# Twelve places for the first round's expert weights, the last in two corners; first gathers from h; FOX pieces in another order

**Profiler page.** How to read it: one execution, slowest core, us unless ns; L and a number is a source line. 1 busy time by engine, 2 the same in 40 slices (tenths; PEclk the granted TensorE clock), 3 DMA queues, 4 the chain that set the end, 5 groups by cost and what they waited for, 6 DMA issues and landing times.

```text
span 1203.7 us, 14325 instructions
## 1 busy us (share of the span) xinstructions
PE 863.8 (72%) x5889; PEld 480.5 (40%) x5889; DVE 305.4 (25%) x691; ACT 159.6 (13%) x350; POOL 81.0 (7%) x145
## 2 busy tenths in 40 slices
PE   8999986646473837388999989975564656565556
PEld 8886632212131303035899954531212221222122
DVE  6684420101010101010576662420101010100102
ACT  1353210000000000000311272100000000000002
POOL 2000049000000000000000000081000000000000
PEclk9999998877887869789899999997978787788879
DMA  9955799999999999999964435899999999999996
GB/s 335 292 214 230 314 408 426 429 428 428 428 429 430 427 429 429 428 427 405 387 223 162 189 140 210 328 426 426 429 428 429 427 427 430 429 429 428 427 420 239
DMA packets 66790, 444.41 MB, mean 369 GB/s; under 512 B 11753, under 2 KB 11761, under 8 KB 46258
## 3 DMA queue, kind: packets, MB, share of 16 engines
q1 hardware_dynamic: 66226, 443.67, 89.8%
q10 hardware_dynamic: 512, 0.02, 0.0%
HBM read 442.60 MB, written 1.05 MB: 369 GB/s over the span
## 4 chain that ended last, share of the span: by engine, by line
DMA 47%; PE 46%; DVE 2%; SPq 2%; issue 1%; ACT 1%; DVEq 0%
DMA ring<-in_expert_w_down_dram 17%; DMA ring<-in_expert_w_up_dram 16%; DMA ring<-in_expert_w_gate_dram 14%; PE ps L1116 10%; PE ps L896 8%; PE ps L1147 7%; PE ps L892 6%; PE ps L908 5%; PE ps L1101 2%; SPq L580 2%; PE ps L1085 1%; PE ps L824 1%; PE ps L1165 1%; PE ps L831 1%; PE ps L1286 1%
## 5 line engine op out<-in xcount | busy, mean ns | idle before, releaser
L1116 PE MATMUL ps<-ring,xT 128*32 128x512 f32 x1792 | 228.1, 667 | 163.2 <-DMA ring<-in_expert_w_up_dram 147.2
L1147 PE MATMUL ps<-ring,xT 128*32 128x512 f32 x992 | 135.7, 701 | 110.5 <-DMA ring<-in_expert_w_down_dram 107.8
L1116 PEld LDWEIGHTS ps<-ring,xT 128*32 128x32 f32 x1792 | 63.0, 121 | 317.9 <-issue 274.6
L2019 DVE TENSOR_TENSOR h<-h,ps 128x512 f32<-128x512 f32 x64 | 44.0, 687 | 295.5 <-PE ps L1165 295.5
L2006 DVE TENSOR_TENSOR xT<-xT,ps 128x512 f32<-128x512 f32 x16 | 11.0, 688 | 415.5 <-PE ps L1116 394.8
L1147 PEld LDWEIGHTS ps<-ring,xT 128*32 128x32 f32 x992 | 35.5, 127 | 195.5 <-issue 162.2
L1085 PE MATMUL ps<-area,xn 128*128 128x128 f32 x512 | 64.9, 288 | 25.1 <-DVE area L1982 16.5
L1085 PEld LDWEIGHTS ps<-area,xn 128*128 128x128 f32 x512 | 61.8, 201 | 38.2 <-DVE h L2019 21.2
L896 PE MATMUL ps<-ring 128*128 128x128 f32 x512 | 62.6, 280 | 0.8 <-DVE ring L1629 0.8
L896 PEld LDWEIGHTS ps<-ring 128*128 128x128 f32 x512 | 61.2, 197 | 1.5 <-issue 1.2
L1165 PE MATMUL ps<-xT,rstd_bc 128*128 128x512 f32 x128 | 59.6, 607 | 1.4 <-ACT xT L1439 1.4
(11 more groups left out here) (267 smaller groups left out, 851.5 us busy)
## 6 DMA issues: line engine op xcount, KB each, us to landing
ring<-in_expert_w_gate_dram SPq DMA_DIRECT2D x62, 2048.0 KB, 19.4
ring<-in_expert_w_up_dram SPq DMA_DIRECT2D x62, 2048.0 KB, 20.3
ring<-in_expert_w_down_dram SPq DMA_DIRECT2D x60, 2048.0 KB, 21.6
ring<-in_gla_w_in_dram SPq DMA_DIRECT2D x5, 2048.0 KB, 15.1
ring<-in_kv_w_dram SPq DMA_DIRECT2D x4, 2048.0 KB, 19.8
ring<-in_fox_w_in_dram SPq DMA_DIRECT2D x4, 2048.0 KB, 19.6
ring<-in_gla_w_out_dram SPq DMA_DIRECT2D x2, 2048.0 KB, 11.9
area<-in_expert_w_gate_dram SPq DMA_DIRECT2D x2, 2048.0 KB, 10.9
```

What stands on the lines that cost most here:

```text
L1116: mm = pe.matmul(PS[quarter(j), a, :], xgT[:, c, quarter(j)], ws[j][:, c, :], start=(c == 0), stop=(c == DC - 1))
L1147: mm = pe.matmul(PS[quarter(j), 2 + half, :], hidT[:, f, quarter(j)], w, start=(f == 0), stop=(f == FC - 1))
L2019: v.tensor_tensor(hs, hs, PS[:, b, :], ALU.add).then_inc(ph.h_added, 1)
```

**Starting point.**

| | before |
|---|---|
| median of 3 runs | 1204.45 us |
| the profiled execution's own time | 1205.48 us |
| its span | 1203.7 us |
| PE / DVE / ACT busy | 863.8 / 305.4 / 159.6 us |
| mean granted TensorE clock | 0.878 |
| read from HBM | 442.60 MB |

**Task.**

```python
for layer in range(2):
    if layer == 0:
        h = h + gla_mixer(rmsnorm(h, gla_norm), w_in, w_a2, b_a, out_norm, w_out)
    else:
        k, v, c = shared_kv(h, kv_norm, kv_w, kv_b_f)      # [1024, 2 * 1024 + 16]
        h = h + fox_mixer(rmsnorm(h, fox_norm), k, v, c, fox_w_in, fox_w_out)
    h = h + hier_moe(rmsnorm(h, ffn_norm[layer]), ...)
return rmsnorm(h, final_norm)

def fox_mixer(x, k, v, c, w_in, w_out):
    q, og = split(x @ w_in)                                # two halves of 1024
    return (forgetting_attention(q, k, v, c) * sigmoid(og)) @ w_out

# experts: top-1 group, top-2 experts in it; for each expert e
hb = silu(xb @ w_gate[e]) * (xb @ w_up[e])                 # w_gate, w_up: [1024, 512]
y  = hb @ w_down[e]                                        # w_down: [512, 1024]
```

**Modification.** Piece 11 of each layer's first round gets a place of its own, in two corners of 8 KB for each partition: xn and a new tile `nook`. It is sent in two halves once the squares of the mixer's result are taken, and the next round's first piece takes the ring place that piece 0 left. `nook` also holds the small tiles that stood alone before (lower, aT, wa, wa2, out_gain, z_f, rstd_d and others). As xn holds weights in the first round, that round gathers straight from h, and the roots are multiplied into the selection; the scaling of x to xn follows the first round's down products. In FOX the order is K0, K1, v0, v1, q0, g0, g1, and q1 is multiplied in the plain form, half ahead of the attention loop and half at its step 3; its heads are written apart by VectorE as they leave PSUM, where ScalarE copied them before. The last three products and additions of g1 and the four sigmoids stand ahead of the loop. At the start there are 6 products that keep TensorE awake and not 12, and the first product waits for one turned block of x only. The product A1 of av1 and the first combination of layer 0's last round are moved.

The diff, cut to its core:

```diff
@@ -53,21 +53,20 @@
 GLA_PIECES, FOX_PIECES = 9, 12
-ANNEX = (6, 7, 10)
+ANNEX = (6, 7, 10, 11)
 RING_FILLS = ROUNDS * PIECES - len(ANNEX)
...
 GLA_AT = {"aq": 0, "ak": 1, "av0": 2, "av1": 3, "ar0": 4, "ar1": 5, "y0": 7, "y1": 8}
-FOX_AT = {"K0": 1, "K1": 2, "v0": 3, "v1": 4, "q0": 5, "q1": 6, "g0": 7, "g1": 9, "y0": 10, "y1": 11}
+FOX_AT = {"K0": 1, "K1": 2, "v0": 3, "v1": 4, "q0": 5, "g0": 6, "g1": 7, "q1": 9, "y0": 10, "y1": 11}
 SUMS_HOME = 6
 NO_PIECE = (SUMS_HOME, FOX_BASE, FOX_BASE + 8)
-assert all(n % RING == SUMS_HOME for n in NO_PIECE)
 GLA_ORDER = ["aq", "ak", "av0", "av1", "ar0", "ar1"]
 FILL = {n: GLA_AT[n] for n in GLA_ORDER}
-FOX_ORDER = ["K0", "K1", "v0", "v1", "q0", "q1", "g0", "g1"]
+FOX_ORDER = ["K0", "K1", "v0", "v1", "q0", "g0", "g1"]
 FILL.update({n: FOX_BASE + FOX_AT[n] for n in FOX_ORDER})
@@ -205,7 +204,7 @@
-WAKE = {"start": 12, "router": 16, "down": 8, "gather": 6}
+WAKE = {"start": 6, "router": 16, "down": 8, "gather": 6}
 PAIRED = (4, 5, 7, 4)
@@ -363,13 +358,15 @@
         ovb = sb("ovb", [P, EXTRA])
-        annex = [carve(SLOT * i, SLOT) for i in range(len(ANNEX))]
+        annex = [carve(SLOT * i, SLOT) for i in range(len(ANNEX) - 1)]
+        corners = [s.rearrange("p (j n) -> p j n", j=JB) for s in (xflat, nook[:])]
         final_g = carve(0, D)
...
         landed = [sem(f"landed{s}") for s in range(RING)]
-        annex_landed = [sem(f"annex_landed{i}") for i in range(len(ANNEX))]
+        annex_landed = [sem(f"annex_landed{i}") for i in range(len(ANNEX) - 1)]
         bank_full = [sem(f"bank_full{b}") for b in range(8)]
@@ -566,6 +563,12 @@
             def expert_piece(ph, rd, k, held=None):
+                if rd.first and k == PIECES - 1 and not ph.overflow:
+                    sp.wait_ge(sem("squared"), (TC, 2 * TC + 1)[ph.layer])
+                    four = part_of_four(ph.layer, rd.times(JB), k)
+                    for half, dst in enumerate(corners):
+                        sp.dma_start(dst, four[:, :, half * HALF:(half + 1) * HALF]).then_inc(sem("half_landed"), 16)
+                    return
                 dst, arrived, _ = ph.home(rd, k)
@@ -599,10 +602,9 @@
                         n = k - in_annex(k)
-                        if n < RING:
-                            await_used(ph.base + n - RING)
-                        else:
-                            await_left(ph, first, n - RING)
+                        await_used(ph.base + n - RING)
+                    elif k == PIECES - 1:
+                        pass
                     elif k == ANNEX[2]:
@@ -687,8 +689,8 @@
             for n, w, n0 in (("K0", kv_w, 0), ("K1", kv_w, HALF), ("v0", kv_w, D), ("v1", kv_w, D + HALF),
-                             ("q0", fox_w_in[0], 0), ("q1", fox_w_in[0], HALF), ("g0", fox_w_in[0], D),
-                             ("g1", fox_w_in[0], D + HALF)):
+                             ("q0", fox_w_in[0], 0), ("g0", fox_w_in[0], D), ("g1", fox_w_in[0], D + HALF),
+                             ("q1", fox_w_in[0], HALF)):
                 cols(FOX_BASE + FOX_AT[n], w, n0)
@@ -926,12 +924,13 @@
             stay_awake(PS[:, 4, :], WAKE["start"])
-            await_evacuated(pe, *[f"g_{x}" for x in X_JOBS])
-            def between(i, j):
-                product(j, "A1")
+            await_evacuated(pe, "g_xT00")
+            def between(i, j, begun=False):
+                if not begun:
+                    product(j, "A1")
                 product(i, "C1")
@@ -1078,11 +1078,11 @@
                 def gather(rd, c):
-                    b = PS[:, 4 + c // 4, (c % 4) * P:(c % 4 + 1) * P]
+                    b, rows = PS[:, 4 + c // 4, (c % 4) * P:(c % 4 + 1) * P], xn
                     if rd.split:
-                        b = PS[:, PAIRED[c // 2], (c % 2) * P:(c % 2 + 1) * P]
+                        b, rows = PS[:, PAIRED[c // 2], (c % 2) * P:(c % 2 + 1) * P], h8
                     for t in range(TC):
-                        mm = pe.matmul(b, xn[:, t, c, :], sel[:, t, :], start=(t == 0), stop=(t == TC - 1))
+                        mm = pe.matmul(b, rows[:, t, c, :], sel[:, t, :], start=(t == 0), stop=(t == TC - 1))
                     return mm
@@ -1120,7 +1120,11 @@
                     ws = []
+                    in_corners = rd.first and not ph.overflow
                     for f in range(FC):
+                        if in_corners and f == FC - 1:
+                            ws.append((None, sem("half_landed"), 48 * ph.layer + 32))
+                            continue
                         home, arrived, value = ph.home(rd, 8 + f)
@@ -1137,13 +1141,17 @@
                                 if half == 0:
-                                    pe.wait_ge(sem("half_landed"), 16 * (ph.layer + 1))
+                                    pe.wait_ge(sem("half_landed"), 48 * (ph.layer + 1))
                                 else:
-                                    pe.wait_ge(ph.y_ready, at_round(ph.number(rd), 2, 1))
-                                    combine(0, SUMMED[0] if ph.layer == 0 else 4)
+                                    if ph.layer == 1:
+                                        pe.wait_ge(ph.y_ready, at_round(ph.number(rd), 2, 1))
+                                        combine(0, 4)
                                     pe.wait_ge(*ws[f][1:])
                             for j in range(JB):
-                                w = ws[f][0][:, j, n] if rd.split_down else ws[j][:, f, n]
+                                if in_corners and f == FC - 1:
+                                    w = corners[half][:, j, :]
+                                else:
+                                    w = ws[f][0][:, j, n] if rd.split_down else ws[j][:, f, n]
                                 mm = pe.matmul(PS[quarter(j), 2 + half, :], hidT[:, f, quarter(j)], w,
@@ -1207,6 +1215,8 @@
                         return
+                    pe.wait_ge(ph.y_ready, at_round(r, 2, 1))
+                    combine(0, SUMMED[0])
                     pe.wait_ge(ph.y_ready, at_round(r, 2, 2))
@@ -1256,18 +1266,22 @@
                 between(i, j)
+            down_cols(["f_q2"], FOX_BASE + FOX_AT["q1"], foxT)
+            for n in range(3):
+                product(FOX_ORDER[-1], f"C{n + 1}")
             pe.wait_ge(sem("c_row"), 16 * FH)
+            pe.wait_ge(sem("finished"), 9)
             gated_f = [gT_f[:, c, :] for c in range(DC)]
             for i in range(FH + 4):
+                if i == EARLY:
+                    down_cols(["f_q3"], FOX_BASE + FOX_AT["q1"], foxT, 1)
                 if i < FH:
-                    if i % 8 == 0:
-                        pe.wait_ge(sem("finished"), 9 + i // 8)
+                    if i == 8:
+                        await_evacuated(pe, "f_q2", "f_q3")
                     b = fill(f"f_s{i}")
...
                     full(pe.matmul(b[:, P:3 * P], q_f[:, i, P:T], k_f[:, i, :], start=True, stop=True), f"f_s{i}")
-                if i < EARLY:
-                    product(FOX_ORDER[-1], f"C{i + 1}")
                 if 3 <= i <= FH + 2:
@@ -1488,10 +1502,12 @@
             def gate_f(i):
-                act.wait_ge(sem("scaled"), 7 + i // 2)
+                act.wait_ge(sem("scaled"), 6 + i // 2)
                 gs = gT_f[:, 2 * i:2 * i + 2, :]
                 a.activation(gs, gs, ACT.Sigmoid).then_inc(sem("gate_done"), 1)
+            for i in range(4):
+                gate_f(i)
             for i in range(FH + 2):
@@ -1499,9 +1515,6 @@
                     ins.then_inc(sem("exp_done"), 1)
-                if i == EARLY:
-                    for n in range(4):
-                        gate_f(n)
                 if i >= 2:
@@ -1587,13 +1590,13 @@
                 freed(take_half(f"m{l}", 0, 0, xT, (1, 4)[l]), f"m{l}_xT00")
-                scale(f"m{l}", 0)
+                inverse(f"m{l}", 0)
                 add(1, 1)
...
                 mean(1)
-                scale(f"m{l}", 1)
+                inverse(f"m{l}", 1)
             class Sums:
@@ -1978,10 +1981,15 @@
                     dve.wait_ge(ph.wsel_turned, r)
+                    early = rd.first and not ph.overflow
                     for t in range(TC):
-                        ins = v.tensor_tensor(sel4[:, t], s_bc,
+                        ins = v.tensor_tensor((wsel4 if early else sel4)[:, t], s_bc,
                                               place[:, t, cols].unsqueeze(2).to_broadcast([P, JB, SLOTS]),
                                               ALU.is_equal)
+                    if early:
+                        step(ins)
+                        for t in range(TC):
+                            ins = v.tensor_scalar(sel[:, t, :], wsel[:, t, :], stat[:, 2, t:t + 1], None, ALU.mult)
                     ins.then_inc(ph.sel_ready, 1)
@@ -2004,6 +2012,11 @@
                     v.tensor_tensor(hid, silu_g, PS[:, 1, :], ALU.mult).then_inc(ph.hid_ready, 1)
+                    if early:
+                        dve.wait_ge(ph.y_full, at_round(r, 2, 2))
```

(83 more changed lines are left out.)

**Effect.** The kernel needs nearly the same time, 0.46% less.

The changed kernel takes 1198.80 us, the median of 6 runs (1197.03 to 1200.71), against 1204.52 us of before on the same chip: ratio 0.9954, 95% interval 0.9941 to 0.9967. That is 5.7 us less, where 13.4 us less had been forecast. The span of the profiled run is 1197.2 us.

A forecast was written before the change was run, and what follows sets the result against it. Weight transfers were taken to bound the expert rounds and TensorE the two mixers. The sum was 1204.4 - 8.4 (place) - 4 (FOX) - 1 (start) = 1191.0 us, range 1186.5 to 1198.

The forecast's parts named there:

- FOX: Second mixer: half of q1 moves into the attention loop, sigmoids with table loads leave it; 4 us less counted.
- a wait ahead of the first softmax: Ahead of the attention loop: some of the time saved inside it returns as waiting; no size of its own given.
- prices for q1: TensorE in the second mixer: a seven-product step costs 6.3 us, the plain form 6.9 us; its work hardly changes.
- The start: Kernel start: half of the warming products go, 1.8 us at most; 1 us less counted.
- the twelfth place: First expert round into the next: early issue of the twelfth piece closes the transfers' gap; 4.2 us a layer, 8.4 us.
- The scaled copy of x leaves the router's path, but two small multiplications enter it: nothing: Router's path ahead of the experts: one scaled copy leaves, two small multiplications enter; claimed net effect nothing.
- lies under transfers: Behind the first expert round: scaling of about 2.5 us of DVE, claimed hidden by weight transfers, so no term in the sum.

**Why the prediction was wrong.**

The time went down as forecast, by 5.7 us and not by 13.4: 1198.8 us where 1191.0 was predicted, outside the range of 1186.5 to 1198.

**The main cause of the gain is FOX.** With the FOX part alone in the kernel before (the new order of pieces, q1 in the plain form, the sigmoids ahead of the attention loop) the time was 1197.5 against 1203.7 us, ratio 0.9948, all that the whole change brings (0.9954). The prediction counted 4 us; the stretch from the first w_out transfer to the last piece before the experts gave 6.5 (131.2 to 124.7 us). TensorE's idle time in it fell from 7.3 to 1.4 us. The wait for the sigmoids and their table loads was 3.9 us of that; the rest are small waits for VectorE's sums and softmax. The prediction had taken off more than came back as a wait ahead of the first softmax. It also had no term for the clock: behind the wait of 3.9 us the granted clock was 0.50 for 1.6 us and 0.75 for 3.2 us, worth 1.6 us of work, and in the changed kernel it stayed at 1.00. Its prices for q1 were both too low by two: the profile has two records for each of these float32 products (a gather of 16 products shows as 32), so a step of seven products is 112 records or 12.5 us and not 6.3, and the plain form 64 records or 13.8 us and not 6.9. The difference between the two is what entered the sum, and it stayed small: 0.6 us forecast, 1.3 us by the corrected count. These 1.3 us more and the 1.6 us of clock less are why TensorE's busy time hardly moved (123.9 us before, 123.3 after). It was forecast to stay, but the clock's part in that is luck. Which of the three FOX steps brings how much was not run.

**The start**, up to the last piece before the experts of layer 0, gave 2.0 us in the traces where 1 was counted.

**The step that failed is the twelfth place: 8.4 us forecast, none found outside the noise.** In the kernel before, the transfers stood still ahead of round 2, for about 4.2 us a layer, and the first round's twelfth piece was to fill that gap from a place of its own. The reading of the gap was right, and it was filled. But the expert rounds got 0.9 us shorter in layer 0 and 2.8 us longer in layer 1, where 4.2 us less had been forecast for each. What was missing is the question how far the transfers may then run ahead. From the issue of piece 10, the first round's last piece for the annex, they have eleven pieces of 2 MB to move (9, 10, 11 and the first eight of round 2) without a further place, 11 x 4.9 = 54 us and a latency; then they need the first place that round 2's products give back. The kernel before gave it 54.8 us after that issue, just in time. The changed kernel gave it at 60.0 and 61.4 us, and the transfers stood still for 3.6 and 5.0 us. With the place taken out again and all else as changed, the time was 1200.0 us, ratio 0.9957 (0.9940 to 0.9974) against 0.9954 (0.9941 to 0.9967): in layer 1 the gap of 5.0 us in round 2 turned back into one of 5.5 us ahead of it.

**Why TensorE came later: two terms that the prediction set to zero.** The first: xn now held weights, so the first round's gather was to read h, with the roots multiplied into the selection, and the prediction said "The scaled copy of x leaves the router's path, but two small multiplications enter it: nothing". That looked at VectorE only. The gather's stationary operand became h with columns 32 bytes apart: one weight load took 334 ns and not 206, and the two halves of the first round's gather 4.0 us each and not 1.8 and 2.0. With the gather reading neighbouring columns of h in the changed kernel (other columns than the right ones, but as many), a load took 191 ns and the kernel 1191.8 us, ratio 0.9901 against 0.9954, which is 6.4 us less. With the gathers from h and the scaling that follows them put alone into the kernel before, it got 5.7 us slower. The trace of before already had the price: its products that turn h with h as the stationary operand show weight loads of 335 ns, beside 202 ns in its other turns of h. The Trainium skill says on the page "SBUF — State Buffer", in the section "Door 1: The DMA port swizzle", that SBUF is read in lines of 16 bytes and that an access pattern which leaves the line each time pays for it, so that four float32 elements are the limit. The stride of eight here lies beyond that, and the loads from h agree in direction (334 against 206 ns).

The second: x was now scaled to xn behind the first round's products, and the prediction said that this "lies under transfers". It takes 2.4 us of VectorE ahead of the additions, round 2's gather waits for them, and TensorE sat idle 3.0 us ahead of that gather and not 1.8. In the kernel with neighbouring columns the granted clock was 0.68 over the 5.3 us of that gather, a mean over time at 1.2 and time at 2.4 GHz, and it took 5.46 us; with the scaling left out as well the clock was 1.00 and it took 3.83. Both together were 2.9 us of the time from piece 10's issue to the first place given back (57.6 and 54.7 us). The time itself went from 1190.0 to 1187.5 us, with intervals that overlap (ratios 0.9859 to 0.9899 and 0.9832 to 0.9876), so this part rests on the traces. The Trainium skill's page "TensorE: Matmul & The Clock Gate", Part 1, ties the clock to how busy TensorE was just before, which fits the longer idle time (3.0 us and not 1.8). The fall didn't come each time: in layer 0 of the changed kernel the same 3.0 us of idle time were followed by a clock of 1.00, in layer 1 by 0.76, and there the gap was the longer one.

**What that leaves open.** With neighbouring columns, the twelfth piece in rows of 4 KB and the scaling left out, round 2 gave its first place back as early as before, and the kernel was 1204.5 x (1 - 0.9854) = 17.6 us faster than before, give or take 2.6 us. Of these, 6.2 are FOX's and 2.0 the start's; 9.4 us are left for the twelfth place and the moved first combination of layer 0's last round together. The expert rounds of its trace say nearly the same: 5.4 us less than before in layer 0 and 3.5 in layer 1. The combination was not run alone: in the trace of the changed kernel the last two groups of down products of layer 0 begin 1.6 us apart and not 2.8, since it no longer stands between them. That would leave some 8 us for the place, near the forecast's 8.4; no run took the place out of that kernel, so this is argued and not shown. Whether rows of 4 KB bring anything is open too.

**What to carry to other kernels.**

A gap in a saturated stream is worth its length only if the stream doesn't meet its next limit: count the pieces that may be in flight after the change, and compare with the time at which the consumer gives back the next place. A consumer with slack in the steady state may have none in the first two rounds. And when an operand moves to another tile, compare its layout there with a row of the trace that has that stride; here it was the stationary operand that paid (334 ns a load and not 206).

**What the runs showed of the hardware.**

- A float32 weight load of 128x128 took 191 to 206 ns with neighbouring columns and 334 ns with columns 32 bytes apart; in the turns of h by a transpose, the loads took 202 ns.
- Each float32 product stands as two records in the profile; prices taken per record must be multiplied by two for each product of the program.
- Round 2's gather came after 3.0 us of idle time in the five traces with the scaling, two layers each. In nine of the ten cases the granted clock fell, to between 0.54 and 0.76, and its 32 records took 5.2 to 6.7 us; in one it stayed at 1.00, and they took 3.83 us. After 1.8 us of idle time, in both layers of the kernel before and of the changed kernel without the scaling, they took 3.83 us each time.
- After 3.9 us of idle time in the attention loop, the same kind of eight records took 1.55 us at a clock of 0.50 and 0.87 us at 1.00.
- The clock also moves the time by itself: between the FOX input and the first w_out transfer the same work took 45.9 us with a clock of 0.93 in the runs before and after, and 42.9 us at 1.00 in the profiled run with FOX alone (1195.41 us, where its median is 1197.50).
